# A hybrid conv and sparse-attention layer on eight cores: counts of the top-k search, tie masks and PSUM banks redealt

### Which function is being tuned?

```python
SEQ, D_MODEL, CHUNK, TOPK, HEADS, HD = 1024, 1024, 64, 256, 8, 64
xn = rms_norm(x, norm_pre_g)
(h, b_gate, c_gate, z_conv, q, k, v, z_attn, q_idx, k_idx, w_idx) = split(xn @ w_in)
y_conv = b_gate * causal_conv3(c_gate * h) * silu(z_conv)          # 512 channels
q, k, q_idx, k_idx = rope_partial(...)                             # first quarter of 64 dims
logits = einsum("bqhd,bsd->bqhs", q_idx, k_idx) * 64 ** -0.5       # 4 index heads
score = einsum("bqh,bqhs->bqs", w_idx * 4 ** -0.5, relu(logits))
score = where(pos < (posq // CHUNK + 1) * CHUNK, score, -inf)
sel = top_k(score, TOPK)              # ties go to the lower index
o = softmax(q . k[sel] * 64 ** -0.5, admissible only) @ v[sel]     # 8 heads x 64
y = concat(y_conv, o * silu(z_attn)) @ w_out
out = x + rms_norm(y, norm_post_g)
```

### Which lines change?

- Six steps of the search (1, 7, 18, 21, 26, 29) are counted by ScalarE alone, over all 1,024 keys, and VectorE does its other tasks (K scaling, rests of V and Q) meanwhile.
- The key of the low half is built by one VectorE operation from the high half and the scaled low half, which ScalarE puts into PSUM in steps 13 and 14. The tie mask and the "over" mask lie in PSUM banks 0 to 3, and S0 waits for the bias.
- The index query is rotated out of PSUM into both copies that its transposes read.
- The conv blocks accumulate in two banks each instead of four; x for the conv is scaled by the row norm ahead of the products, on GpSimd, instead of h after them.
- Tables, x for the conv and two K gathers are issued ahead of units 7 to 10. Two V tiles are evicted after the search. One more 512 KB place for weights is added at the end of xl's memory.
- The lists of TensorE, ScalarE and VectorE are redealt.

```diff
-TAIL_PLACES = (6, 3, 4, 2, 0, 1, 5)
+TAIL_PLACES = (6, 3, 7, 5, 4, 2, 0, 1)
-PE_STEPS = steps("""W1.0 W1.1 W1.2 W1.3 W2.0 W2.1 W2.2 W2.3 S0 W3.0 W3.1 S1 T0 W3.2 W3.3 T1 O0 W4.0 W4.1 S2 T2 O1 W4.2 W4.3 T3 O2
-W5.0 W5.1 T4 S3 O3 W5.2 W5.3 T5 Y O4 F0 F1 T6 O5 F2 T7 F3 O6 F4 O7 F5 G0 G1 G2""")
+PE_STEPS = steps("""W1.0 W1.1 S0 W1.2 W1.3 W2.0 W2.1 W2.2 W2.3 T0 W3.0 T1 O0 S1 W3.1 W3.2 W3.3 S2 T2 W4.0 W4.1 O1 W4.2 W4.3 O2 T3 S3 T4
+W5.0 W5.1 O3 T5 W5.2 W5.3 O4 Y T6 O5 F0 F1 F2 F3 O6 T7 F4 O7 F5 G0 G1 G2""")
-TASKS = {2: ["H7"], 3: ["H8"], 4: ["R4", "R5"], 5: ["H9"], 6: ["H10"], 7: ["R6", "R7"], 9: ["P", "H11"], 12: ["B"], 18: ["Q", "V0"], 19: ["V1"], 20: ["V2"], 22: ["V3"],
-         25: ["V4"], 28: ["V5"], 29: ["H20"], 31: ["V6", "V7"]}
-V_BANK = (2, 5, 6, 0, 1, 3, 4, 7)
+ACT_TASKS = {3: ["H7"], 5: ["H8"], 6: ["H9"], 8: ["H10"], 10: ["P"], 11: ["H11"], 13: ["L0"], 14: ["L1"], 16: ["Q"], 17: ["V0"], 19: ["V1"], 20: ["V2"], 22: ["V3"],
+             25: ["V4"], 28: ["V5"], 30: ["H20"]}
+DVE_TASKS = {1: ["R4", "R5"], 7: ["R6", "R7"], 18: ["Q", "V0"], 21: ["V1", "V2"], 26: ["V3", "V4"], 29: ["V5"]}
+V_BANK = (2, 5, 6, 0, 1, 3, 5, 6)
-CONV_BANK = {H_BLOCK: 0, C_BLOCK: 4}
+CONV_BANKS = {H_BLOCK: (4, 7), C_BLOCK: (5, 6)}
+SPLIT_BANKS = slice(3, 5)
...
+        def counted_alone(step):
+            return step in DVE_TASKS
+        over, equal = (banks[:, b:b + 2, :].rearrange("p b s -> p (b s)") for b in (0, 2))
...   # rotate(): the last two operations may write both copies
+            if copies is not None:
+                to = copies
+                x1, x2, a, b = (t.unsqueeze(2).to_broadcast((P, heads, 2, RH)) for t in (x1, x2, a, b))
-            rotate(dve, V, iq[:, 0:IH * HD], IH, S["iq_rope"])
+            rotate(dve, V, pb[2][:, 0:IH * HD], IH, S["iq_rope"], iq[:])
...   # SyncE
-                for n in (7, 8, 9, 10):
-                    load_unit(n)
-                gather_k(0)
-                load_unit(11)
-                gather_k(1)
                 ... tables, xg, taps
-                sp.wait_ge(S["x_lo"], KB + 2)
+                sp.wait_ge(S["x_lo"], KB + HALVES)
                 ... xo
+                gather_k(0)
+                gather_k(1)
+                for n in (7, 8, 9, 10):
+                    load_unit(n)
                 gather_k(2)
+                load_unit(11)
                 gather_k(3)
...   # GpSimd
-            g.tensor_scalar(qiH[HD:P, :, :], qiH[0:HD, :, :].bitcast(F32), 1.0, None, ALU.mult).then_inc(S["qi_hi"], 1)
+            g.tensor_tensor(xg[:], xg[:], rb[:].unsqueeze(1).to_broadcast((P, KB, OWN)), ALU.mult).then_inc(S["xg_ready"], 1)
-                if n == POOL_UNITS[1]:
-                    pool.wait_ge(S["bias_ready"], 1)
...   # TensorE
-            k_second(3, 2, (0,))
+            k_second(3, 2)
             pe.wait_ge(S["iq_rope"], 6)
             ... transposes of iq
-            k_second(3, 2, (1,))
...
                     if a == 0:
                         pe.wait_ge(S["qT_lo"], 1)
-                        pe.wait_ge(S["h_ready"], 1)
+                        pe.wait_ge(S["bias_ready"], 1)
...   # ScalarE
+                if s[0] == "L":
+                    n = int(s[1:])
+                    act.wait_ge(S["k_raw"], 2 * PAIRS)
+                    A(banks[:, SPLIT_BANKS.start + n, :], key[:, half[n]].bitcast(U16)[:, 0::2], ACT.Copy, scale=LOW).then_inc(S["low_ready"], 1)
-                    A(kd[:], key[:].bitcast(I16)[:, 1::2], ACT.Identity, bias=need[:], scale=65536.0).then_inc(S["kd_ready"], 1)
...   # count on ScalarE
+                cols = slice(0 if counted_alone(step) else HALF, SEQ)
...   # VectorE, between the halves and in a step
-                    V.tensor_scalar(need[:], cand[:], -65536.0, None, ALU.mult).then_inc(SM, 1)
-                    V.tensor_tensor(key[:], kd[:], key[:].bitcast(U16)[:, 0::2], ALU.add).then_inc(SM, 1)
+                    V.scalar_tensor_tensor(key[:], key[:].bitcast(I16)[:, 1::2], cand[:], banks[:, SPLIT_BANKS, :].rearrange("p b s -> p (b s)"), ALU.subtract, ALU.add).then_inc(SM, 1)
+                if not alone:
+                    V.tensor_scalar(junk_of(step)[:, 0:HALF], src, cand[:], None, ALU.is_gt, ALU.add, accum_out=cnt[:]).then_inc(st, 1)
+                if alone:
+                    V.tensor_scalar(ge[:], below[:], SEQ - 2.0 * TOPK, None, ALU.is_le).then_inc(st, 1)
...   # VectorE, after the search
-            V.tensor_scalar(mE[:], key[:], cand[:], None, ALU.is_equal).then_inc(st, 1)
+            V.tensor_scalar(equal, key[:], cand[:], None, ALU.is_equal).then_inc(st, 1)
-            V.tensor_tensor_scan(mC[:], mE[:], zero[:].to_broadcast((P, SEQ)), RANK0, ALU.add, ALU.add).then_inc(st, 1)
+            V.tensor_tensor_scan(mC[:], equal, zero[:].to_broadcast((P, SEQ)), RANK0, ALU.add, ALU.add).then_inc(st, 1)
-            V.scalar_tensor_tensor(mE[:], mC[:], need[:], over[:], ALU.subtract, ALU.is_gt).then_inc(st, 1)
-            scale_h()
+            V.scalar_tensor_tensor(equal, mC[:], need[:], over, ALU.subtract, ALU.is_gt).then_inc(st, 1)
```

More of the change, by code:

```diff
@@ L59 @@
 OVER = 4.0 * SEQ
+LOW = 2.0 ** -BITS
 WARM_UP = 9
@@ L206, in build @@
         adm2, _, _ = place("adm2", [P, SEQ], F32, o_kd)
-        more = ((o_key, o_kd), (o_rot, o_rot + 4 * SEQ))
+        o_end = x_end - 2 * 4 * SEQ
+        more = ((o_key, o_kd), (o_rot, o_rot + 4 * SEQ), (o_end, o_end + 4 * SEQ))
         more_raw = [place(f"more_raw{a}", [P, 2 * HALF], F32, o)[0] for a, (o, _) in enumerate(more)]
@@ L271, in build @@
         yTl, _, e = place("yTl", [P, KB, P], F32R, e)
-        assert e <= x_end
-        over, _, _ = place("over", [P, SEQ], F32, o_Pr + 4 * SEQ)
+        assert e <= o_end
         oS, _, e = place("oS", [P, DM], F32, o_Pr)
@@ L340, in out_psum, with steps_done @@
             return pb[b][:, 0:cols.stop - cols.start]
+        def counted_alone(step):
+            return step in DVE_TASKS
+        def steps_done(step):
+            return sum(2 if counted_alone(n) else 3 for n in range(step))
         def junk_of(step):
             return junk_high if step < BITS else junk_low
+        over, equal = (banks[:, b:b + 2, :].rearrange("p b s -> p (b s)") for b in (0, 2))
         block = ctx.enter_context(nc.Block())
@@ L399, in unit_arrived, with rotate @@
             return unit_loaded[place_of(n)], 16 * sum(1 for m in range(n + 1) if place_of(m) == place_of(n) and not in_hi_half(m))
-        def rotate(waits, e, src, heads, st):
+        def rotate(waits, e, src, heads, st, copies=None):
             c = cosq[:].unsqueeze(1).to_broadcast((P, heads, RH))
@@ L585, in _ @@
             pool.wait_ge(S["ki_rest"], 1)
-            for n in range(4, 12):
+            g.tensor_scalar(r_diag[:, HALO:OWN], ident[:], own, None, ALU.mult).then_inc(S["r_built"], 1)
+            g.tensor_scalar(r_diag[:, 0:HALO], ident[:, P - HALO:P], halo, None, ALU.mult).then_inc(S["r_built"], 1)
+            g.tensor_scalar(half_rstd[:], own, 0.5, None, ALU.mult)
+            g.tensor_scalar(half_rstd2[:], own, 0.5, own, ALU.mult, ALU.mult)
+            pool.wait_ge(S["r_built"], 2)
+            split_unit(4)
+            pool.wait_ge(S["xg_loaded"], 16)
+            pool.wait_ge(S["gp_loaded"], 16)
+            g.tensor_tensor(xg[:], xg[:], gp[:].unsqueeze(2).to_broadcast((P, KB, OWN)), ALU.mult).then_inc(S["xg_ready"], 1)
+            for n in (5, 6):
+                split_unit(n)
+            pool.wait_ge(S["xg_ready"], 1)
+            pool.wait_ge(S["r_ready"], 1)
+            g.tensor_tensor(xg[:], xg[:], rb[:].unsqueeze(1).to_broadcast((P, KB, OWN)), ALU.mult).then_inc(S["xg_ready"], 1)
+            for n in range(7, 11):
                 split_unit(n)
@@ L747, in conv_unit @@
                         cols = slice((k % 2) * HALF + cb * P, (k % 2) * HALF + (cb + 1) * P)
-                        i = mm(pb[CONV_BANK[b] + cb][:, 0:OWN], unit_raw(n)[:, cols], xg[:, k, :], start=(k == 0), stop=(k == KB - 1))
+                        acc = pb[CONV_BANKS[b][cb // 2]][:, (cb % 2) * OWN:(cb % 2 + 1) * OWN]
+                        i = mm(acc, unit_raw(n)[:, cols], xg[:, k, :], start=(k == 0 and cb % 2 == 0), stop=(k == KB - 1 and cb % 2 == 1), skip_group_check=True)
                 i.then_inc(S["own_unit"] if j < 3 else S["own_psum"], 1)
@@ L772, in _ @@
             k_second(2, 2)
-            k_second(3, 2, (0,))
+            k_second(3, 2)
             pe.wait_ge(S["iq_rope"], 6)
             for h in range(IH):
-                i = nc.tensor.transpose(pb[2][:, h * P:(h + 1) * P], iq[:, h * HD:h * HD + P], ident[:])
+                i = nc.tensor.transpose(pb[2][:, h * P:(h + 1) * P], iq[:, h, :, :].rearrange("p c d -> p (c d)"), ident[:])
             i.then_inc(S["qiT_psum"], 1)
-            k_second(3, 2, (1,))
             k_second(4, 2)
-            k_second(5, 2, (0,))
+            k_second(5, 2)
             norm_rows(0)
-            k_second(5, 2, (1,))
+            k_second(6, 2, (0,))
             norm_rows(1)
-            k_second(6, 2, (0,))
```

(93 more changed lines are left out.)

121 lines of the change are left out of this document (45 added, 76 removed).

### What did one profiled run look like?

One profiled execution on the slowest core, in us unless ns is written; L12 is line 12 of the kernel. 1 busy time (PEld: TensorE's weight loads), 2 busy tenths in 40 slices (PEclk: granted clock), 3 DMA queues, 4 the chain that ended last, 5 costly groups with the idle time before them and its releaser, 6 DMA issues.

```text
span 190.1 us, 2876 instructions; the slowest of 8 cores (188.0 to 190.1 us)
## 1 busy us (share of the span) xinstructions
PE 180.5 (95%) x972; PEld 151.1 (80%) x972; DVE 138.0 (73%) x333; ACT 126.5 (67%) x225; POOL 119.1 (63%) x71
## 2 busy tenths in 40 slices
PE   6999999997999999999999999997999999999990
PEld 6888888886668888888888888997678886889970
DVE  0536550867889848978799999999779977977444
ACT  3556686685768558566275668594579997968460
POOL 1120500294745488384691999990999999999910
PEclk9999999999999999999999999999999999999999
DMA  5999999999300486896602599964657665378002
GB/s 158 235 265 291 336 330 303 295 355 301 113 2 0 174 295 190 228 309 97 233 2 45 94 368 328 291 205 141 210 203 225 222 191 160 124 226 295 0 0 110
DMA packets 13870, 37.78 MB, mean 199 GB/s; under 512 B 2192, under 2 KB 4624, under 8 KB 13856
## 3 DMA queue, kind: packets, MB, share of 16 engines
q1 hardware_dynamic: 13712, 37.34, 65.0%
q10 hardware_dynamic: 144, 0.26, 0.4%
HBM read 34.39 MB, written 0.52 MB: 184 GB/s over the span
## 4 chain that ended last, share of the span: by engine, by line
PE 44%; DVE 21%; ACT 12%; POOL 12%; issue 5%; DMA 3%; DVEq 1%; ACTq 0%; POOLq 0%
PE banks L624 9%; PE banks L626 8%; PE banks L625 8%; POOL wlo L538 8%; ACT junk_high L1069 5%; ACT junk_low L1069 3%; DVE VP L1194 3%; DMA wraw<-units 3%; DVE ge L1306 3%; POOL cv L606 3%; PE banks L918 3%; DVE cand L1308 3%; DVE mC L1319 2%; PE banks L637 2%; PE banks L903 2%
## 5 line engine op out<-in xcount | busy, mean ns | idle before, releaser
L538 POOL TENSOR_TENSOR wlo<-wraw,whi 128x1024 fp32r<-128x1024 f32 x25 | 59.6, 2407 | 24.3 <-ACT whi L961 18.7
L961 ACT ACTIVATE whi<-wraw 128x1024 fp32r<-128x1024 f32 x25 | 25.9, 1053 | 6.1 <-DMA wraw<-units 6.1
L624 PE MATMUL banks<-whi,xh 128*128 128x512 f32 x72 | 28.2, 392 | 0.0
L626 PE MATMUL banks<-whi,xl 128*128 128x512 f32 x72 | 28.0, 389 | 0.0
L625 PE MATMUL banks<-wlo,xh 128*128 128x512 f32 x72 | 28.0, 389 | 0.0
L624 PE MATMUL banks<-xh,whi 128*128 128x512 f32 x52 | 20.5, 395 | 0.0
L626 PE MATMUL banks<-xh,wlo 128*128 128x512 f32 x52 | 20.3, 390 | 0.0
L625 PE MATMUL banks<-xl,whi 128*128 128x512 f32 x52 | 20.3, 390 | 0.0
L1069 ACT ACTIVATE junk_low<-key,cand 128x512 bf16<-128x512 f32 x16 | 11.6, 724 | 10.8 <-DVE cand L1308 7.4
L1069 ACT ACTIVATE junk_high<-key,cand 128x512 bf16<-128x512 int16 x16 | 11.5, 721 | 8.6 <-DVE cand L1308 7.5
L626 PEld LDWEIGHTS banks<-whi,xl 128*128 128x128 f32 x72 | 13.5, 188 | 2.8
(11 more groups left out here) (236 smaller groups left out, 470.7 us busy)
## 6 DMA issues: line engine op xcount, KB each, us to landing
wraw<-units SPq DMA_DIRECT2D x29, 512.0 KB, 5.2
rows<-x_rows SPq DMA_DIRECT2D x8, 512.0 KB, 16.2
xraw<-xT SPq DMA_DIRECT2D x6, 512.0 KB, 13.7
more_raw<-units SPq DMA_DIRECT2D x5, 512.0 KB, 4.4
whi_raw<-units SPq DMA_DIRECT2D x4, 512.0 KB, 7.0
iqraw<-w_iq SPq DMA_DIRECT2D x2, 520.0 KB, 19.6
adm<-admit SPq DMA_DIRECT2D x2, 512.0 KB, 5.1
xg<-own_T SPq DMA_DIRECT2D x1, 520.0 KB, 6.5
```

The lines of the kernel that those rows point to most:

```text
L538: g.tensor_tensor(unit_lo(n), unit_raw(n), unit_hi(n).bitcast(F32), ALU.subtract).then_inc(S["w_lo"], 1)
L624: mm(acc, lh, rh, start=first, stop=False)
L626: return mm(acc, ll, rh, start=False, stop=last)
L961: A(unit_hi(n), unit_raw(n), ACT.Copy).then_inc(S["v_w_hi"] if n in V_UNITS else S["w_hi"], 1)
```

### How long did it take before?

| | before |
|---|---|
| time, median of 3 runs | 194.15 us (193.91 to 197.09) |
| profiled execution: span of its slowest core | 190.1 us |
| spans of the eight cores | 188.0 to 190.1 us |
| granted TensorE clock, both dies | 0.997 and 0.995 |
| TensorE busy | 180.5 us (95%) |
| VectorE busy | 138.0 us (73%) |
| ScalarE busy | 126.5 us (67%) |
| GpSimd busy | 119.1 us (63%) |

### Did it help?

The edit cost 0.81% of the run time.

| | before | after |
|---|---|---|
| time, median of 20 runs each | 193.4 us (192.36 to 197.09) | 194.66 us (193.6 to 196.12) |
| ratio of comparable runs | | 1.0081 [1.0059, 1.0102] |
| profiled execution: span of its slowest core | 190.1 us | 193.4 us (whole time 195.38 us) |
| spans of the eight cores | 188.0 to 190.1 us | 187.2 to 193.4 us |
| TensorE, VectorE, ScalarE, GpSimd busy | 180.5, 138.0, 126.5, 119.1 us | 180.4, 127.4, 129.5, 117.4 us |

The kernel is 0.8% slower, with an interval that leaves out zero. Ratios, and medians over cores, leave out those of a half of the chip that ran at a lower granted clock (about 0.85), and the cores left are called undisturbed; the experiments had many runs with such a half, so some of their times rest on one run, and core spans are then the better measure.

What follows compares the result with a forecast made beforehand. TensorE was taken as the bound, busy 180.5 of 190.1 us. 194.15 - 1.3 (index query) - 1.0 (first score product) - 0.5 + 0 to 3 (stall at S0) gave 191.4 to 194.4; 192.5 us was taken, range 190.2 to 195.0.

Steps and rivals of the forecast that it cites:

- TensorE bounds it, the change adds no columns, it can win only waits: Whole kernel: TensorE busy 180.5 of 190.1 us, next to no matmul columns added or removed, so only its waits can be won.
- The strongest other side: Early search counts: late units cost the search its gain, TensorE waits 7 us at S0, 198.5 us; over 2% slower: 0.04.
- The index-query wait of 1.3 us goes: Rotated index query: TensorE's wait of about 1.3 us should go, as the rotation reads PSUM and GpSimd no longer blocks it.
- About 1.0 us ahead of the first score product, and a few tenths for waits later: TensorE's waits: 1.0 us won before S0, depending on the search, plus a few tenths for later VectorE- and GpSimd-paced waits.
- The search loop starts 1.5 to 2 us earlier: Start of the search: the loop begins perhaps 1.5 to 2 us earlier, shortening the chain to the bias.
- Re-key, tie mask, full counts: about 10.5 us in all, bias at 122 to 123 us: Search chain: re-key 4.4 to 1.4 us, tie mask 2.2 to 1.2, counts net 3 to 4; with other terms near 10.5.
- A stall of about 3 us at S0: First score product: TensorE arrives near 119.3 us, bias ready at 122 to 123, so about 3 us of waiting.

### Why the prediction had the time in its range and the direction wrong

The forecast was 192.5 us within 190.2 to 195.0, against 194.15 of before; measured were 194.66 us, a ratio of 1.0081 [1.0059, 1.0102] to the kernel before. A small gain was forecast and a small loss came. That the time still lay in the range was luck: the range left room for a stall of up to 3 us at the first score product, that stall was 0.5 us at most, and waits elsewhere filled the room.

**The main cause.** The change issues two SBUF-to-SBUF copies (`xo`, 512 KB each) at 47 us instead of 79 us, ahead of the K gathers, and both ahead of weight units 7 to 10. At that time SyncE needed 4.0 to 8.9 us to issue the second copy and, on seven cores, 2.6 to 4.1 us for the first gather behind it, so the units were issued at up to 68.4 us instead of 61.8 to 62.6. ScalarE then waited up to 3.5 us for a unit early in the search, GpSimd split it late, and TensorE, the bound, stood still for up to 2.3 us at a V unit (a weight unit of the V product) near 75 us, with everything behind it later. Opposite edits show it. With the copies alone moved back behind the gathers, that wait was gone on every core at full clock (three of fourteen kept 0.60 to 0.70 us at a V unit near 65 us), the cores of one profile took 187.0 to 189.5 us, and the median core fell from 190.2 us (the changed kernel) to 188.0 us, under the 189.2 us of the kernel before. With the new issue order alone put into the old kernel, four of six cores at full clock got V waits of 0.4 to 3.2 us and the median core rose from 189.4 to 191.2 us. It takes both halves of the order: with the copies left early in the changed kernel but the units put ahead of the gathers, the V wait was gone too, and the median core took 187.8 us against 189.4 of the old kernel. How far the repaired kernel is below the old one in time has no interval: single runs of 191.48 and 191.31 us with the copies late and of 191.60 us with the units first stand beside 192.44 and 195.31 us of the old kernel on one chip and a median of 192.82 us on the other.

Point by point:

- **"TensorE bounds it, the change adds no columns, it can win only waits"**: held. It was busy for 180.4 us against 180.5. The step that failed is what was put beside it: waits were only subtracted, apart from the one at the first score product, S0. On the core that became the slowest (core 4) idle time rose from 3.42 to 7.90 us, 2.21 us of it at the V unit.
- **"The strongest other side: units for the early counts arrive later behind tables and K gathers, the search loses its gain, TensorE waits 7 us at S0, 198.5 us"**: half of it came. The units were late, but not from the tables and gathers alone: with only two K gathers put ahead of the units, the old kernel took 1.0029 [0.9974, 1.0083] of its time and had no V wait. The copies in front of the gathers made them late. The loss came at a V unit 50 us ahead of S0, and on the slowest core it was a third of the one named (2.21 of 7 us). The sum had no term for it, though the diff shows the copies going ahead of the units.
- **"The index-query wait of 1.3 us goes"**: it went wholly on three cores, and the rotation's first operation was no longer held up (0.19 us, against 1.88 us on core 2 before). On the other five cores TensorE still waited 0.64 to 1.95 us. There VectorE began the rotation late, behind ScalarE's `w_raw`, and ScalarE had waited 1.5 to 2.8 us for a weight unit at 39 to 41 us (at most 0.45 us on the other three) and 0.2 to 1.8 us for rows of x at 41 to 42 us. On every core a new wait ate into the gain. ScalarE finished `std` at the same time (46.6 us), but its reciprocal now stood behind two K operations on VectorE, and TensorE waited 0.63 to 0.76 us for it on all cores, and 0.46 us in two places behind. The timelines of core 3, the old kernel first, show it:

```profile
46.74 0.20 DVE L1212 RECIPROCAL rstd<-stdT 128x8 f32<-128x8 f32 x1 [0.69 <-ACT stdT L1030]
```

```profile
45.77 1.20 DVE L1226 TENSOR_TENSOR ks<-ks,rotS 16x1024 f32<-16x1024 f32 x1
47.01 0.68 DVE L1228 TENSOR_TENSOR kk<-kc,ks 16x512 f32<-16x512 f32 x1
47.62 0.18 DVE L1230 RECIPROCAL rstd<-stdT 128x8 f32<-128x8 f32 x1
```

- **"About 1.0 us ahead of the first score product, and a few tenths for waits later"**: read from one core. Only core 2 of the old kernel waited 1.0 us there; on the other seven TensorE did not wait at that place, so there was nothing to win. The few tenths went, and other waits came in their place (`yTl`, below).
- **"The search loop starts 1.5 to 2 us earlier"**: wrong. It began at 63.3 to 65.1 us, against 62.5 to 63.4 before.
- **"Re-key, tie mask, full counts: about 10.5 us in all, bias at 122 to 123 us"**: the size came out near, by terms that were not the ones priced; the terms named add up to 9.2 to 10.7 us. The re-key was priced at 3.0 us from core 2, where its VectorE operation took 3.15 us beside a GpSimd operation; on the other seven cores it had taken 1.22 or 1.23 us, so that the step fell from 2.4 to 1.28 us and won 1.1. Yet from the start of the search to the tie mask core 3 took 50.9 us against 58.4, so the rest of the search won about 6.4 us there, where the counts had been priced at 3 to 4. The tie mask was priced from core 2's 2.2 us; on the others it had taken 0.75 to 1.51 us, and with 1.29 us after it won nothing there. The gain at the end had no term: on seven cores the selection and the bias, 2.96 + 2.77 us before and 1.29 + 1.22 after, because GpSimd no longer ran beside them, and on core 2 the scan, 4.34 us before and 2.29 after. The bias was ready at 120.6 to 125.7 us.
- **"A stall of about 3 us at S0"**: mis-sized. It was 0.46 to 0.52 us on six cores and nothing on two, the fastest among them. On the fastest the bias was ready at 120.6 us and S0 ran at 120.8. On the slowest both came 5 us later, the bias because the search had begun 1.3 us later and ScalarE then waited 3.48 us for the unit ahead of a count, TensorE because of its waits: it began the conv at 121.4 us, where 115.5 were forecast.
- A second small cost was not forecast: TensorE waited 0.93 to 1.12 us for VectorE's `yTl` (a low part, made by subtraction) before an output product on three cores. A little ahead of it VectorE's split of a weight unit took 3.31 us on core 4 (wait 1.12 us) and 1.31 us on core 3 (no wait), but on core 2, with a wait of 0.93 us, it took 1.32 us, so the split explains at most part of it:

```profile
149.91 3.31 DVE L1348 TENSOR_TENSOR wlo<-wraw,whi 128x1024 fp32r<-128x1024 f32 x1
```

  The wait stayed, at 0.18 to 1.16 us, on some cores of the kernels without the V wait, and the old kernel had none, with either of the two changed orders of issue. So it belongs to another part of the change, by position to the redealt lists, but no run took it away.

Open: why a weight unit and rows of x landed late at 39 to 42 us on five cores, since both programs issue the same transfers up to there, and a repeat of the changed kernel showed an index-query wait above 0.2 us on two cores only (1.13 and 0.37 us); and the difference of 0.99 us in TensorE's modelled busy time on core 4 (180.38 against 179.39 us), which is the remainder of the 5.5 us by which its last matmul came later.

### What carries over to other kernels?

When a diff moves a transfer forward, price three things: its landing, its issue, and everything that the same engine issues behind it. Look in the trace for the first transfer behind it that a busy engine waits for, and follow that wait to the bounding engine. If nobody needs the moved transfer early, leave it behind those that someone does. And where the slowest of eight cores is the metric, read an operation's duration on several cores before it goes into a sum: the 3.15 us of the re-key and the 1.0 us at S0 stood on one core of the old kernel and on none of the other seven. When an operation gets faster with its operands moved, look also at what the engine beside it did.

### What did the runs show of the hardware?

- The time to issue a transfer is not fixed. Right behind its twin, the same `xo` copy took 0.67 to 0.71 us at 80 us with the queue otherwise quiet, and 4.0 to 8.9 us at 47 us among other traffic; a K gather took 0.57 us, or 2.6 to 4.1 us behind that copy on seven of eight cores. SyncE issues nothing else meanwhile. What fills up in the queue, no run here shows. The Trainium skill, in "DMA: Bandwidth & Descriptors", section "Issuing engines are not separate DMA queues", states that issuing from several engines only saves the time the sequencer needs for it, usually small beside the transfer itself. Here that time was what cost, and no run tried a second issuing engine. The same page of the Trainium skill, in "Rules for kernel authors", advises to issue a transfer early and to wait for it late, so that its setup overlaps with computing. For these two copies, with the gathers and the units behind them, the measurement decides against it: issued late, they gave the median core 2.2 us (190.2 against 188.0). Issued early with the units ahead of the gathers, they did no such harm (187.8 us on another chip, against 189.4 for the old kernel there).
- Beside a busy GpSimd, two VectorE operations kept their time with an operand in PSUM and did not with all operands in SBUF. The re-key took 1.28 us on all eight cores with an operand in PSUM and GpSimd at work. In SBUF it took 3.15 us on core 2 of the old kernel and 3.30 to 3.38 us on all eight cores of the old kernel with the new issue order, where GpSimd's operation had begun ahead of it, and 1.22 or 1.23 us on the seven old cores where GpSimd had not begun. The scan took 2.29 us reading PSUM beside GpSimd's split of a unit, on eight cores. Reading SBUF beside such a split it took 4.33 or 4.34 us (core 2 of the old kernel, and all eight cores of the old kernel with only two gathers ahead), and 2.29 us with GpSimd idle (all eight cores with the new issue order). On seven cores of the old kernel it met GpSimd's work on K instead; there the scan took 2.29 us (2.76 on one) and GpSimd's rest of K 2.5 to 4.1 us, against 2.4 us on core 2.
- The selection and the bias do not show this, though they got faster with an operand in PSUM: 2.96 and 2.77 us in SBUF beside GpSimd, 1.29 and 1.22 us with the PSUM operand and GpSimd idle, and 1.28 and 1.22 us in SBUF with GpSimd idle. GpSimd's split beside the SBUF forms took 3.34 us, against 2.38.
